# Neighbourhood attention in column blocks of 8 rows by 16 columns, with 256 near keys each in place of 512

### What is the reference?

```python
def neighbourhood_attention(q, k, v, k_ctx, v_ctx, rpb):
    B, T, H, Dh = q.shape
    rows = T // GRID_W                      # 512 // 64 = 8
    kh = min(WIN_H, rows)                   # 8
    kw = min(WIN_W, GRID_W)                 # 16
    ...
    cols = jnp.arange(GRID_W, dtype=jnp.int32)
    col_start = jnp.clip(cols - kw // 2, 0, GRID_W - kw)
    col_idx = col_start[:, None] + jnp.arange(kw, dtype=jnp.int32)[None, :]
    ...
    def one_row(r):
        rs = jnp.clip(r - kh // 2, 0, rows - kh)
        ...
        s_loc = einsum('bchd,bicjhd->bhcij', q_row, k_win) * scale + bias
        s_ctx = einsum('bchd,bnhd->bhcn', q_row, k_ctx) * scale
        s = jnp.concatenate([s_loc.reshape(B, H, GRID_W, n_loc), s_ctx], -1)
        p = jax.nn.softmax(s, -1)
        ...
```

### What was edited?

The 512 queries are cut into four blocks of 8 rows by 16 columns (128 queries each). A block needs only 32 columns of keys, which is 256 near keys, so a unit has 256 + 256 = 512 keys. The queries are stored in block order by the copy out of the transposing PSUM tile. The near keys are read in place as 8 runs of 32. The near values have keys on partitions and cannot be read in place, so all latent value rows are written to DRAM and read back in block order by 16 transfers. The bias table has three kinds (left edge, middle, right edge). Blocks are the outer loop now, heads the inner one.

```diff
+class Windows:
+    BLOCKS, WIDE, SPAN = 4, 16, 32
+    KEYS = SEQ // 64 * SPAN
+    FIRST = (0, 8, 24, 32)
+    KIND = (0, 1, 1, 2)
+
+    def __init__(self, nc, ctx, bias_src, rows):
...
+        self.bias = ctx.enter_context(nc.sbuf_tensor("na_bias", [P, 3, H8, self.KEYS], F32))
+        later = ctx.enter_context(nc.sbuf_tensor("na_window_rows", [P, 4, H8 * 64], F32))
+        self.values = [rows[:, 0:2, :], rows[:, 2:4, :], later[:, 0:2, :], later[:, 2:4, :]]
...
+        self.bias_before = {0: 0, heads: 1, 3 * heads: 2}
+        self.values_before = {0: 0, 2 * heads: 1}
+
+    def keys(self, k, b):
+        return k.rearrange("p (r c) -> p r c", c=64)[:, :, self.FIRST[b]:self.FIRST[b] + self.SPAN]
+
+    def load(self, sp, rows_stored):
+        sp.dma_start(self.dram.rearrange("(t p) n -> p t n", p=P), self.rows[:, 0:LT, :]).then_inc(rows_stored, 16)
+        sp.dma_start(self.bias[:, 0, :, :], self.bias_src[0]).then_inc(self.bias_landed[0], 16)
+        sp.wait_ge(rows_stored, 16)
+        rows = self.dram.rearrange("(j r c) n -> r c j n", j=2, c=64)
+        for b in range(self.BLOCKS):
+            for r in range(4):
+                sp.dma_start(self.values[b][r * 32:(r + 1) * 32, :, :],
+                             rows[r, self.FIRST[b]:self.FIRST[b] + self.SPAN]).then_inc(self.values_landed[b // 2], 16)
+            if b in (0, 2):
+                sp.dma_start(self.bias[:, 1 + b // 2, :, :], self.bias_src[1 + b // 2]).then_inc(self.bias_landed[1 + b // 2], 16)

 def turn_stacks(...):
-            for dst, src in ahead:
-                sp.dma_start(dst, src).then_inc(ahead_landed, 16)
+            if ahead is not None:
+                ahead(sp, stored)
...
-                nc.scalar.activation(hi, ps[u % 4][:, 0:src.shape[1] * P], ACT.Copy).then_inc(hi_ready, 1)
+                nc.scalar.activation(hi, turned_as(u, hi, src.shape[1] * P), ACT.Copy).then_inc(hi_ready, 1)

 def paired_attention(...):
...
                 pe.wait_ge(tkept, first[2 * c + 2])
+                if windows is not None and g in windows.values_before:
+                    pe.wait_ge(windows.values_landed[windows.values_before[g]], 128)
...
             def maximum(i):
+                if windows is not None and i % 2 == 0 and i // 2 in windows.bias_before:
+                    dve.wait_ge(windows.bias_landed[windows.bias_before[i // 2]], 16)

 def odd_layer(...):
-                def unit(h, t):
-                    q = qs[:, h, t * P:(t + 1) * P]
-                    b = bias[:, h, 6 - 2 * t:14 - 2 * t, :].rearrange("p i c -> p (i c)")
-                    mms = [(q, kh[:, h, 0:SEQ], 0, SEQ, True, False), (q, kl[:, h, 0:SEQ], 0, SEQ, False, True),
-                           (q, kh[:, h, SEQ:TOK], SEQ, TOK, True, False),
-                           (q, kl[:, h, SEQ:TOK], SEQ, TOK, False, True)]
-                    return mms, TOK, [VN[:, i, h * 64:(h + 1) * 64] for i in tiles], b, None
+                def unit(h, b):
+                    q = qs[:, h, b * P:(b + 1) * P]
+                    L = windows.KEYS
+                    near_h, near_l = (windows.keys(k[:, h, 0:SEQ], b) for k in (kh, kl))
+                    mms = [(q, near_h, 0, L, True, False), (q, near_l, 0, L, False, False),
+                           (q, kh[:, h, SEQ:TOK], L, L + CTX, False, False),
+                           (q, kl[:, h, SEQ:TOK], L, L + CTX, False, True)]
+                    values = [windows.values[b][:, j, h * 64:(h + 1) * 64] for j in range(2)] + \
+                        [VN[:, i, h * 64:(h + 1) * 64] for i in range(LT, NT)]
+                    return mms, L + CTX, values, windows.bias[:, windows.KIND[b], h, :], None
...
+                nc.clear_and_free_semaphores(windows.bias_landed + windows.values_landed)
```

More of the change, by code:

```diff
@@ L1389, in _, with turn_stacks @@
                     eng(dst, src).then_inc(kept, 1)
-def turn_stacks(nc, jobs, ident, ahead=(), ahead_landed=None):
+def turn_stacks(nc, jobs, ident, ahead=None):
     with Stage(nc) as st:
@@ L1403, in turn_stacks, with turned_as @@
         kept = st.sem("kept")
+        stored = st.sem("stored")
         block = st.block()
+        def turned_as(u, hi, c):
+            flat = ps[u % 4][:, 0:c]
+            return flat if len(hi.shape) == 2 else flat.rearrange("p (r b c) -> p r b c", b=hi.shape[2], c=hi.shape[3])
         @block.sync
         def _(sp):
-            for dst, src in ahead:
-                sp.dma_start(dst, src).then_inc(ahead_landed, 16)
+            if ahead is not None:
+                ahead(sp, stored)
         @block.gpsimd
@@ L1443, in _ @@
                 if lo is None:
-                    nc.vector.tensor_tensor(hi[64:P], ps[u % 4][64:P, 0:c], hi[64:P].bitcast(F32), ALU.subtract) \
+                    nc.vector.tensor_tensor(hi[64:P], turned_as(u, hi, c)[64:P], hi[64:P].bitcast(F32), ALU.subtract) \
                         .then_inc(kept, 1)
@@ L1447, in _, with paired_attention @@
                     nc.vector.tensor_tensor(lo, ps[u % 4][:, 0:c], hi.bitcast(F32), ALU.subtract).then_inc(kept, 1)
-def paired_attention(nc, groups, ident, early=None, spare=None, bias_landed=None, taps=None):
+def paired_attention(nc, groups, ident, early=None, spare=None, windows=None, taps=None):
     units = [u for g in groups for u in g[1]]
@@ L1631, in keep @@
                 if len(to) == 1:
-                    nc.vector.tensor_copy(to[0], po[g % 2][:, 0:P]).then_inc(done, 1)
+                    src = po[g % 2][:, 0:P]
+                    if len(to[0].shape) == 3:
+                        src = src.rearrange("p (r c) -> p r c", c=to[0].shape[2])
+                    nc.vector.tensor_copy(to[0], src).then_inc(done, 1)
                     return
@@ L1636, in keep @@
                 nc.vector.tensor_tensor(to[1], po[g % 2][:, 0:P], to[0].bitcast(F32), ALU.subtract).then_inc(done, 1)
-            if bias_landed is not None:
-                dve.wait_ge(bias_landed, 16)
             kept = 0
@@ L3213, in _ @@
                 tt(catT[:, j, :], YT[:, j, :], pm[j][:, :], ALU.mult)
-NDR = 14
+class Windows:
[4 more added lines that the diff above has]
+    def __init__(self, nc, ctx, bias_src, rows):
+        self.nc, self.bias_src, self.rows = nc, bias_src, rows
+        self.bias = ctx.enter_context(nc.sbuf_tensor("na_bias", [P, 3, H8, self.KEYS], F32))
+        later = ctx.enter_context(nc.sbuf_tensor("na_window_rows", [P, 4, H8 * 64], F32))
+        self.values = [rows[:, 0:2, :], rows[:, 2:4, :], later[:, 0:2, :], later[:, 2:4, :]]
+        self.dram = nc.dram_tensor("na_v_rows", (SEQ, H8 * 64), F32).ap()
+        self.bias_landed = [nc.alloc_semaphore(f"na_bias_landed{kind}", num=Stage.LONG + 43 + kind) for kind in range(3)]
+        self.values_landed = [nc.alloc_semaphore(f"na_values_landed{i}", num=Stage.LONG + 42 * i) for i in range(2)]
+        heads = H8 // 2
+        self.bias_before = {0: 0, heads: 1, 3 * heads: 2}
[13 more added lines that the diff above has]
+                sp.dma_start(self.bias[:, 1 + b // 2, :, :], self.bias_src[1 + b // 2]).then_inc(self.bias_landed[1 + b // 2], 16)
 def odd_layer(nc, d, x, modT, gates, cst, mod_dram, ahead, arrived):
@@ L3260, in odd_layer @@
             with ExitStack() as c2:
-                bias = sb("na_bias", [P, H8, NDR, 64], c2)
-                bias_landed = nc.alloc_semaphore("na_bias_landed", num=Stage.LONG + 45)
-                turn_stacks(nc, [(Q[:, :, h * 64:(h + 1) * 64], qs[:, h, :], None) for h in range(H8)] +
+                windows = Windows(nc, c2, d["na_bias"], VN)
+                turn_stacks(nc, [(Q[:, :, h * 64:(h + 1) * 64],
+                                  qs[:, h, :].rearrange("p (b r c) -> p r b c", b=Windows.BLOCKS, c=Windows.WIDE), None)
+                                 for h in range(H8)] +
                             [(K[:, grp[0]:grp[-1] + 1, h * 64:(h + 1) * 64], kh[:, h, grp[0] * P:(grp[-1] + 1) * P],
@@ L3266, in odd_layer, with block_of @@
                              for h in range(H8) for grp in (tiles[:LT], tiles[LT:])], ident,
-                            [(bias[:, :, :, :], d["na_bias"])], bias_landed)
-                def unit(h, t):
-                    q = qs[:, h, t * P:(t + 1) * P]
-                    b = bias[:, h, 6 - 2 * t:14 - 2 * t, :].rearrange("p i c -> p (i c)")
-                    mms = [(q, kh[:, h, 0:SEQ], 0, SEQ, True, False), (q, kl[:, h, 0:SEQ], 0, SEQ, False, True),
-                           (q, kh[:, h, SEQ:TOK], SEQ, TOK, True, False),
-                           (q, kl[:, h, SEQ:TOK], SEQ, TOK, False, True)]
-                    return mms, TOK, [VN[:, i, h * 64:(h + 1) * 64] for i in tiles], b, None
-                paired_attention(nc, [([], [unit(2 * k, t), unit(2 * k + 1, t)], (catT[:, 4 + k, t * P:(t + 1) * P],))
-                                      for k in range(H8 // 2) for t in range(LT)], ident, bias_landed=bias_landed)
+                            windows.load)
+                def unit(h, b):
[8 more added lines that the diff above has]
```

(18 more changed lines are left out.)

### Where does the old version spend its time?

The page is one execution under the profiler, slowest core; times in us unless marked ns, Lnnn a source line. Parts: engine busy times, 40 slices in busy tenths (PEclk is TensorE's granted clock), DMA queues, the critical chain, the costliest instruction groups (busy, mean ns, idle before and its releaser), DMA issues. The chain is left out here.

```text
span 4102.2 us, 73249 instructions
## 1 busy us (share of the span) xinstructions
PE 3689.6 (90%) x31078; PEld 2564.6 (63%) x31078; DVE 1926.3 (47%) x3695; ACT 1140.6 (28%) x2378; POOL 646.5 (16%) x687
## 2 busy tenths in 40 slices
PE   6978888999989997999879777899999997999999
PEld 4844673444448783868653222497788876777877
DVE  4688751000035554767630000355577456656762
ACT  2123610000022503444310000225422223663221
POOL 0014400111102301535200000014100001430000
PEclk7988999999999998999989999999999999999999
DMA  5142248999942213010269999810233321012322
GB/s 174 46 167 74 78 170 334 389 394 393 394 158 108 81 37 139 4 44 4 97 269 401 401 399 403 310 53 22 68 93 97 94 89 44 22 47 72 93 93 82
DMA packets 195500, 660.18 MB, mean 161 GB/s; under 512 B 27708, under 2 KB 86076, under 8 KB 145368
## 3 DMA queue, kind: packets, MB, share of 16 engines
q1 hardware_dynamic: 182392, 621.16, 40.4%
q0 software_dynamic: 12784, 34.35, 3.2%
HBM read 626.01 MB, written 29.44 MB: 160 GB/s over the span
## 5 line engine op out<-in xcount | busy, mean ns | idle before, releaser
L3591 DVE TENSOR_TENSOR ffn_w_lo<-ffn_landing,ffn_w_hi 128x1024 fp32r<-128x1024 f32 x128 | 156.9, 1225 | 290.4 <-ACT ffn_w_hi L3569 290.4
L3540 PE MATMUL ffn_ps<-ffn_inT_hi,ffn_w_hi 128*128 128x512 f32 x704 | 276.9, 393 | 0.8 <-PEq L70 0.8
L3540 PE MATMUL ffn_ps<-ffn_inT_lo,ffn_w_hi 128*128 128x512 f32 x704 | 276.2, 392 | 0.0
L3540 PE MATMUL ffn_ps<-ffn_inT_hi,ffn_w_lo 128*128 128x512 f32 x704 | 275.6, 392 | 0.0
L2090 PE MATMUL up_ps<-w_quarter,rowsT 128*64 128x512 f32 x1024 | 237.1, 606 | 34.2 <-DMA w_quarter<-in_moe_w 34.0
L2090 PE MATMUL down_ps<-w_quarter,hiddenT 128*64 128x512 f32 x1024 | 235.7, 599 | 32.3 <-DMA w_quarter<-in_moe_w 31.0
L2090 PE MATMUL gate_ps<-w_quarter,rowsT 128*64 128x512 f32 x1024 | 235.0, 604 | 30.5 <-DMA w_quarter<-in_moe_w 21.7
L2004 POOL DMA_INDIRECT summed_dram<-gains_then_rows,part_row x48 | 74.7, 1556 | 929.9 <-DVE gains_then_rows L2221 925.0
L2151 ACT ACTIVATE rowsT<-misc_ps 128x384 f32<-128x384 f32 (+1 forms) x64 | 27.8, 437 | 601.9 <-PE misc_ps L2079 600.4
L2214 DVE TENSOR_TENSOR gain_then_hidden<-up_ps,gain_then_hidden 128x768 f32<-128x768 f32 (+1 forms) x32 | 26.4, 825 | 348.9 <-PE up_ps L2102 180.2
L2090 PEld LDWEIGHTS down_ps<-w_quarter,hiddenT 128*64 128x64 f32 x1024 | 68.4, 136 | 190.6 <-issue 128.9
(11 more groups left out here) (746 smaller groups left out, 8373.0 us busy)
## 6 DMA issues: line engine op xcount, KB each, us to landing
w_quarter<-in_moe_w SPq DMA_DIRECT2D x384, 1024.0 KB, 18.0
ffn_landing<-in_f_w_up SPq DMA_DIRECT2D x88, 512.0 KB, 3.6
ada_ring<-in_ada_w SPq DMA_DIRECT2D x80, 512.0 KB, 5.9
ffn_landing<-in_f_w_down SPq DMA_DIRECT2D x44, 512.0 KB, 3.6
w_landing<-in_od_w_in SPq DMA_DIRECT2D x13, 1024.0 KB, 6.3
w_landing<-in_a_w_in SPq DMA_DIRECT2D x12, 1024.0 KB, 5.1
ada_landing<-in_ada_w SPq DMA_DIRECT2D x8, 1024.0 KB, 12.8
w_landing<-in_ev_w_in SPq DMA_DIRECT2D x6, 1024.0 KB, 5.2
```

Of the source, the lines that this page charges most:

```text
L3540: mm = nc.tensor.matmul(ps[c % 4][:, :], w[:, c % NP, cols], h[:, k, :], start=(k + i == 0), stop=(k == KD - 1 and i == 2))
L3591: nc.vector.tensor_tensor(wl[:, c % NP, :], land[:, c % NL, :], wh[:, c % NP, :].bitcast(F32), ALU.subtract).then_inc(split, 1)
```

### What were the times without the change?

| what | value |
|---|---|
| median of three runs | 4112.97 us |
| the profiled execution, its own time | 4104.29 us |
| its span in the profile | 4102.2 us |
| TensorE matmul busy | 3689.6 us (90%) |
| VectorE busy | 1926.3 us (47%) |
| ScalarE busy | 1140.6 us (28%) |
| GpSimd busy | 646.5 us (16%) |

### What did the forecast say?

TensorE was taken to bind the attention stage: 23 us saved, less 3 for waits, gives 20; less 1 for store and reload and 2 for clearing, about 18 net. Predicted 4095 us, range 4087 to 4105.

### What happened to the run time?

Run time went down by 0.51%.

The changed kernel took 4087.85 us, the median of four runs (4085.71 to 4091.55). The kernel before took 4113.08 us (4107.97 to 4115.49, four runs). The ratio is 0.9949, with a 95% interval of 0.9938 to 0.9961: a gain of 25.2 us between the medians, of 21 us by the ratio, and of 16 to 26 us by its interval. The time is inside the range of 4087 to 4105 us, near its fast end, and 7 us under the 4095 us forecast.

A forecast was written before the change was run, and what follows sets the result against it.

The forecast's parts named there:

- TensorE binds the stage, and a unit falls from 768 to 512 keys: Attention stage: TensorE, busy 69.38 of 72.20 us, sets the pace at 2.26 us a unit, and fewer keys cut its work.
- A unit was put at 1.54 us and 49 us for 32: TensorE in the attention stage, per head and 128 queries: scores 0.48 us, transposes 0.55, value matmuls 0.51.
- TensorE's smaller work was put at 23 us: Attention stage: TensorE's 32 units after the change take 49 us, 23 us less than before.
- I take 3 us off for waits between them: Attention stage: TensorE, ScalarE and VectorE come close to each other, so waits between them take 3 us from the gain.
- ScalarE, put at about 1.5 us a unit: Attention stage: ScalarE falls from 1.78 us a unit to between 1.19 and 1.78, by estimate about 1.5.
- 1 us for the store and reload of the value rows: Behind the transposing stage of 17.8 us: 3 MB of added value-row transfers, issued by about its end, cost 1 us.
- the strongest way to end slower: Start of attention stage: value rows reloaded some 30 us late hold up TensorE's first value matmul, giving 4123 us.
- 2 us for one more clearing of semaphores: Added clearing of semaphores: a border like the one where TensorE waits 1.9 us, counted as 2 us lost.

### Why was the prediction right about the cause and short in the size?

**TensorE binds the stage, and a unit falls from 768 to 512 keys: right.** The main cause of the gain is TensorE's smaller work per unit. When the redundant matmuls and transposes of 768 keys were added back to TensorE alone in the changed kernel, the attention stage went from 55.0 back to 74.2 us and the kernel to 4112.3 us, the time of the kernel before (ratio 0.9998, 0.9989 to 1.0008).

**A unit was put at 1.54 us and 49 us for 32: right in total, with two errors that cancel.** It measured 1.525 us (a pair of units in 3.05 us), 48.8 us for 32, against 2.19 us before. The four score matmuls were put at 0.48 us and took 0.57, since the first gap of a unit is 0.23 us and not 0.12. The four transposes were put at 0.55 us and took 0.45 on average. They were scaled from a duration of 0.82 us for six, but before the change the work that followed six transposes started after 0.57 and 0.75 us. The value products, put at 0.51 us, took 0.51. That the total came out within 1% is in part luck. The Trainium skill, "TensorE: Matmul & The Clock Gate", section "Back-to-back issue gap", gives N/2.4 + 2.5 ns between isolated matmuls at full clock, an estimate of 109 ns for 256 columns. The trace has 0.12 us, some 10% more, in a stream of matmuls with weight loads between them.

**TensorE's smaller work was put at 23 us: too large.** The forecast subtracted the bare 49 us of 32 units from a stretch of 72.2 us before, which contains the start of the stage, where TensorE also waits. In the steady pace the difference is (2.19 - 1.525) times 32, 21.3 us, and about 2 of these are the buffers' (1.59 to 1.525). The work alone, put back in the changed kernel, was worth 19.2 us of the stage, and 18.7 us when both kernels had two buffers.

**"I take 3 us off for waits between them": the step that failed.** The pace came out at TensorE's own sum, with nothing lost. Two things were missed. With the matmuls of the low part of the keys left out, VectorE set a pace of 1.40 us a unit, so in the changed kernel it keeps up with TensorE with 0.12 us to spare; and ScalarE, put at about 1.5 us a unit, was busy for 1.27 (40.63 us in all). And the prediction left out that 512 keys fit one PSUM bank, so that there are four score buffers in place of two and the transposes are not one unit behind. With the two buffers put back the pace was 1.59 us and the stage 58.1 us: the 3 us of waits exist then, and the buffers remove them. So this term had the wrong sign: the change removed about 3 us of waits and added none.

**1 us for the store and reload of the value rows: an overestimate.** SyncE's last issue of the reload came at about 1324.7 us, ahead of the end of the transposing stage, whose stretch lasted 17.79 us after and 17.77 before. At full clock the way from its first matmul to the first score was 15.05 to 15.06 us in three kernels with the reload and 15.07 in one without it. The first value product, at 1337.0 us, did not wait for it; the strongest way to end slower, a reload 30 us late, did not come about. In a kernel with the keys cut but none of the additions the time was 4087.5 us, against 4087.85 with them.

**2 us for one more clearing of semaphores: wrong, it costs nothing.** The distance from the last output copy to the next stage's first matmul is 0.69 us in both kernels. The 1.9 us wait at the start of the attention stage is the cost of a border between stages; the clearing added at its end is not a border of its own.

**The sum.** The forecast was 23 us by TensorE, less 3, 1 and 2, which makes 17 (it was stated as about 18). Measured in the stage were 21.8 us, from 76.81 to 54.99, of which 18.7 to 19.2 are TensorE's work and 2.6 to 3.1 the buffers. So a term that was 4 us too large and terms of 6 us that did not exist partly cancelled, and a gain of 3 us was left out. That the time fell inside the range of 4087 to 4105 us owes something to this. The medians differ by 25.2 us with an interval of 16 to 26, which holds the 21.8. That the rest is scatter is argued, not shown: in the profiles the time behind the stage varies from 2697.6 to 2706.4 us with no order that follows the change.

### What carries over to other kernels?

Sum the binding engine's stage from start intervals in the timeline, one shape at a time and not from the durations of rows, compare a steady pace with a steady pace, and then ask what a smaller unit does to the number of buffers: here a unit that fits one PSUM bank doubled them, which removed 3 us of waits that a cut of work alone would have left. Before paying for a further cut, find the pace of the next engine: here it was 8% behind, so only half of the next saving came through. Data rearranged through DRAM cost nothing here, since it was issued behind a stage of 17.8 us and the last of its transfers were over by 1333 us, 4 us ahead of the first value product.

### What did the runs show of the hardware?

The granted clock falls within the first 5 us or so of the attention stage in five of the six profiles. Ahead of it lie the border at which TensorE waited 1.9 us and, in the changed kernel, a transposing stage in which it was busy for 12.68 of 17.79 us. The windows are of the changed kernel, and then of the kernel with only the keys cut, 1.4 us after its first score:

```profile
1330.00:1332.00 2.00, 1.82 (x9) 1.53 (x8) 1.90 (x9) 1.02 (x3) 0.01 (x1) 0.50 0.98 280
```

```profile
1327.50:1329.50 2.00, 1.26 (x11) 1.06 (x9) 1.90 (x9) 0.97 (x3) 0.00 (x0) 1.00 0.00 0
```

A granted clock of 0.50 is the lower level, 1.2 GHz. In that stretch the score matmuls of 256 columns start 0.21 us apart, at full clock 0.12:

```profile
1330.03 0.42 PE L1524 MATMUL score_ps<-na_k_lo,na_q_stack 128*128 128x256 f32 x1
1330.24 0.42 PE L1524 MATMUL score_ps<-na_k_hi,na_q_stack 128*128 128x256 f32 x1
1330.46 0.42 PE L1524 MATMUL score_ps<-na_k_lo,na_q_stack 128*128 128x256 f32 x1
```

The stretch at the lower level is not equally long. The windows around it are of the kernel before and of the changed kernel:

```profile
1332.00:1337.00 5.00, 4.59 (x22) 4.01 (x21) 3.19 (x11) 3.51 (x8) 2.87 (x3) 0.66 0.01 3
```

```profile
1329.00:1337.00 8.00, 7.72 (x39) 6.99 (x37) 6.68 (x29) 5.69 (x13) 3.07 (x4) 0.57 0.43 137
```

A mean of 0.66 over 5 us and of 0.57 over 8 us are, by estimate, 3.4 and 6.9 us at the lower level. So the clock did not help the change: it was low for longer in the changed kernel, and at equal clocks the stage would likely have gained somewhat more than 21.8 us.

The kernel with only the keys cut kept the clock at 1.00 through the whole stage and took 53.50 us, against 54.99 at a mean of 0.94 with the whole change, at the same pace in the middle. The 1.5 us are thus likely the clock's. Why that kernel kept the clock stays open. That no transfers run beside the start of its stage is not enough: in the kernel before none run there either (a DMA share of 0.01), and its clock fell. Its border and its transposing stage, busy for 11.71 of 16.74 us, look like those of the two-buffer kernel (11.71 of 16.82 us), whose clock fell.
